# Five copies of window state moved from the decode turns into the projections of a decoder step

### Which function is being tuned?

```python
p = h @ w_in                                        # (1024, 3072): q, k, v of both attentions
k_past = jnp.take(cache_k_sb, page_table, axis=0)   # 16 pages of 128 rows for each of 8 sequences
v_past = jnp.take(cache_v_sb, page_table, axis=0)
o_sb_s = sb_sample(qa_s, ka_s, va_s, k_past, v_past, sb_logit_bias)
kc = jnp.concatenate([state_k_win, kd_s], axis=1)   # (8, 2048 + 4, 8 heads, 64)
vc = jnp.concatenate([state_v_win, vd_s], axis=1)
...
return (..., kc[:, n_buf + T - keep_s:], vc[:, n_buf + T - keep_s:])
```

### What was edited?

Five of the sixteen state copies are issued by GpSimd at the start of its part of the projections' stage, after a wait for four low parts of weights (those of groups 0 and 1). The eleven at the start of the prompt's attention stay; the decode turns issue none. Which rows are copied is the same.

```diff
             def rows_out(tile, prompt, sample, name, ready, value):
...
+            pool.wait_ge(sem("w_low"), 4)
+            move_state(pool, 1)
             flat = "b (t p) h d -> p (b t) (h d)"
...
-        MOVES = (11, 0, 0, 0, 1, 1, 1, 1, 1)
+        MOVES = (11, 5)
 
         def move_state(pool, turn):
             for n in range(sum(MOVES[:turn]), sum(MOVES[:turn + 1])):
...
                 pool.tensor_copy(q_b, q_wide[:, :, b:b + 1, :].rearrange("p c o n -> p (c o) n"))\
                     .then_inc(sem("q_b_ready"), 1)
-                if b >= 1 and 3 + b < len(MOVES):
-                    move_state(pool, 3 + b)
```

### Where does the old version spend its time?

The page is one execution under the profiler, slowest core; times in us unless marked ns, Lnnn a source line. Parts: engine busy times, 40 slices in busy tenths (PEclk is TensorE's granted clock), DMA queues, the critical chain, the costliest instruction groups (busy, mean ns, idle before and its releaser), DMA issues.

```text
span 2472.3 us, 37860 instructions
## 1 busy us (share of the span) xinstructions
PE 2304.7 (93%) x12921; PEld 1901.2 (77%) x12921; DVE 1549.5 (63%) x3167; ACT 942.2 (38%) x1432; POOL 393.3 (16%) x370
## 2 busy tenths in 40 slices
PE   7998988998999798999899889999999999999996
PEld 7997765666566446985577688999989899999895
DVE  4352331333444434678998778777777777777777
ACT  3225542444444512223355633333333333333332
POOL 0001000000000000000000044333333333333320
PEclk9999987889999898999999999999999999999998
DMA  4226977877766621203254699999999999999982
GB/s 130 87 88 224 332 237 271 275 263 263 267 207 209 196 66 37 83 21 106 92 197 178 243 333 342 317 313 315 314 313 311 316 315 311 312 313 313 311 294 78
DMA packets 224111, 568.20 MB, mean 230 GB/s; under 512 B 18065, under 2 KB 96466, under 8 KB 221330
## 3 DMA queue, kind: packets, MB, share of 16 engines
q1 hardware_dynamic: 174994, 327.75, 40.2%
q0 software_dynamic: 49024, 239.23, 27.6%
HBM read 528.24 MB, written 105.12 MB: 256 GB/s over the span
## 4 chain that ended last, share of the span: by engine, by line
PE 79%; DVE 8%; DMA 4%; ACT 3%; SPq 3%; issue 2%; POOL 0%; ACTq 0%; DVEq 0%
PE psum L2065 20%; PE psum L2056 16%; PE psum L405 7%; PE psum L1560 5%; PE psum L1839 5%; PE psum L2046 3%; DMA sample<-in_cache_v_sb_dram 3%; PE psum L1862 3%; PE psum L1420 3%; PE psum L1001 3%; PE psum L1055 2%; PE psum L991 2%; PE psum L1073 2%; PE psum L1023 1%; SPq L926 1%
## 5 line engine op out<-in xcount | busy, mean ns | idle before, releaser
L2065 PE MATMUL psum<-expert_parts 128*128 128x512 f32 x2304 | 550.3, 394 | 0.8 <-DVE expert_parts L2184 0.8
L2065 PEld LDWEIGHTS psum<-expert_parts 128*128 128x128 f32 x2304 | 426.7, 188 | 87.3 <-DVE expert_parts L2184 1.8
L2056 PE MATMUL psum<-h_parts,expert_parts 128*128 128x384 f32 x2304 | 444.5, 341 | 2.9 <-DVE expert_parts L2179 1.5
L2056 PEld LDWEIGHTS psum<-h_parts,expert_parts 128*128 128x128 f32 x2304 | 403.0, 189 | 10.9 <-issue 1.8
L2126 ACT ACTIVATE expert_parts<-peer 128x1024 fp32r<-128x1024 f32 x128 | 135.8, 1061 | 358.9 <-PE psum L2065 332.8
L2179 DVE TENSOR_TENSOR expert_parts<-psum,expert_parts 128x512 fp32r<-128x512 f32 x192 | 132.8, 692 | 147.2 <-ACT expert_parts L2120 147.2
L2222 DVE SCALAR_TENSOR_TENSOR kept<-experts,kept 128x1024 f32<-128x1024 f32 x160 | 205.0, 1281 | 8.3 <-DMA experts<-in_peer_v_dram,kept 3.0
L2031 POOL DMA_INDIRECT experts<-in_peer_v_dram,kept x160 | 192.6, 1204 | 70.5 <-issue 47.5
L1839 PE MATMUL psum<-h_whole,gate_table 128*128 128x384 f32 x512 | 180.6, 497 | 10.5 <-ACT gate_table L1891 10.5
L1331 DVE TENSOR_TENSOR sample_parts<-sample,sample_parts 128x512 fp32r<-128x512 f32 x128 | 85.5, 690 | 166.9 <-ACT sample_parts L1184 166.5
L405 PE MATMUL psum<-projection_parts 128*128 128x256 f32 (+1 forms) x1440 | 174.5, 283 | 3.8 <-DVE projection_parts L511 3.8
(11 more groups left out here) (281 smaller groups left out, 3287.1 us busy)
## 6 DMA issues: line engine op xcount, KB each, us to landing
peer<-in_peer_v_dram SPq DMA_DIRECT2D x128, 512.0 KB, 5.0
peer<-in_peer_u_dram SPq DMA_DIRECT2D x96, 512.0 KB, 5.4
sample<-in_cache_k_sb_dram SPq DMA_DIRECT2D x128, 256.0 KB, 3.9
sample<-in_cache_v_sb_dram SPq DMA_DIRECT2D x128, 256.0 KB, 3.0
out_dram<-in_state_k_win_dram POOLq DMA_DIRECT2D x8, 4088.0 KB, 54.4
out_dram<-in_state_v_win_dram POOLq DMA_DIRECT2D x8, 4088.0 KB, 41.2
gates_dram<-gate_table SPq DMA_DIRECT2D x12, 2048.0 KB, 7.3
experts<-gates_dram SPq DMA_DIRECT2D x32, 768.0 KB, 6.8
```

Source lines behind the costliest of these rows:

```text
L2056: last = pe.matmul(bank(6)[:, 0:ND], lhsT=u_t[s][:, a, k, :], rhs=h1_r[:, b, k, 0:ND], start=(k == 0 and n == 0), stop=(k == KD - 1 and n ...
L2065: last = pe.matmul(bank(2 * t + half), lhsT=weight[s][:, a, t * P:(t + 1) * P], rhs=v_r[s][:, b, half * 512:(half + 1) * 512], start=(firs ...
```

### How fast was the old version?

| what | value |
|---|---|
| time, median of 3 runs | 2478.3 us (2473.87 to 2479.03) |
| profiled execution, its time and its span | 2474.16 us, 2472.3 us |
| busy share of the span: PE, DVE, ACT, POOL | 93%, 63%, 38%, 16% |
| first and last L405 piece of the chain | 21.55 us, and to about 203 us |
| low parts of weight group 1 (L511) end | 28.56 us |
| weight halves of 512 KB (L330), issue to landing, min/median/max | 3.5/4.8/8.5 us |
| the 16 state copies (L570), first and last issue | 211.5 us, 627.5 us |
| length of the decode turns that begin at 497.0 and 619.4 us, a copy in each | 60.7 us, 58.0 us |
| the copies' time from issue to landing, min/median/max | 15.9/47.7/140.9 us |

### Did it help?

The kernel now needs 1.3% more time.

The changed kernel takes 2508.65 us (median of 4 runs, 2498.56 to 2513.87) against 2476.54 us: a ratio of 1.0127, 95% interval 1.0098 to 1.0156, or 32 us slower. Its profiled execution took 2513.87 us, the highest of the four, in a span of 2512.1 us; before it was 2474.16 us and 2472.3 us.

A forecast was written before the change was run, and what follows sets the result against it. PE was taken to bound the projections, with 480 matmuls in 59.22 us. From 2478.3 us, 32 of stall and 2 of lower clock were added and 14 of decode-turn gain subtracted: 2498 us, range 2482 to 2513.

The forecast's parts named there:

- upper end of the range: Projections: group 2's second half caught as well, 15 us more, giving 2513 us.
- Packet for packet: DMA queues: copy and weight packets pass one for one, two of each on every engine in 6 us.
- Which load is caught: Projections: group 2's loads slip through; of group 3's 64 packets per engine the copies let about 17 pass by 92 us.
- The size of the stall: Projections: group 3 ready near 98 us, PE wants it at 66 us, so 32 us of stall.
- The term for the clock: Projections, behind the stall: 2 us added for a lower clock.
- Who stalls: Projections: PE itself waits for group 3, counted from 0, which it wants at 66 us.
- The gain in the turns: Decode turns without copies: 12.2 us saved in four turns plus an estimated 2 for the first turn's copy, 14 us.
- The sum: Whole kernel: 2478.3 + 34 of cost in the projections - 14 of gain in the turns = 2498 us.
- The rival: Projections: queues share by bytes, weights arrive in time, only the turns' 14 us count, 2464 us; chance of faster 0.12.

### Why the prediction came out right, and where its terms were off

I had forecast 2498 us (2482 to 2513), 20 us above the 2478.3 us then known for the kernel before: 34 of cost in the projections less 14 of gain in the decode turns. The kernel takes 2508.65 us, 32 us over the kernel before (2476.54 us). Direction and mechanism were right; the cost came out larger (39.9 us in the trace) and the gain smaller (5.6 us in the traces), and both made the time longer than forecast. The time lies near the upper end of the range, but not for the reason that I gave for that end, a half of the third weight group caught as well. The main cause is that five state copies issued back to back in the projections keep packets of 64 KB in front of the weight loads' packets of 1 KB for 65 us. The DMA engines serve the two queues packet for packet (84 against 85 packets in 14 us, 4.45 MB against 0.09 MB), so a weight half that used to land in 4.8 us took 56.5 us, PE stood 36.2 us, and the projections ended 39.9 us later.

- **Packet for packet.** I read this from 6 us of one copy in a decode turn (33 packets against 31). It held for as long as loads waited beside the copies: 269 packets against 271 from 47 to 93 us. From 41 to 93 us 284 packets of the weights passed, 17.8 on each engine, where I had reckoned 17. With the copies cut into 4 KB packets it was 1024 against 1015, the weights got 68 GB/s instead of 6, and their longest load fell from 56.5 to 20.3 us. This agrees with what the Trainium skill states in "DMA: Bandwidth & Descriptors", section "Queues, rings and completion order": each DMA engine goes round between the queues that have work and changes over only at the end of a packet. How many descriptors the page puts into a packet is not seen here; the unit that was passed one for one is the packet that the profile counts, 1 KB for the weights (0.28 MB in 271).
- **Which load is caught.** Each weight group of 1 MB is loaded one group ahead. I said that the third group's load (group 2) would slip through and the fourth's be caught. So it was: the third was split into its high and low parts by 43 us, and the fourth's halves landed at 98 and 99.5 us.
- **The size of the stall.** I had 32 us plus 2 for a lower clock. Measured were 36.2 us of stall, 3.2 us in which the projections' matmuls (L407) were longer (177.7 us against 174.5), and a start 0.5 us later: 39.9. I had let the weights be split near 98 us; it was 101.9, because the five copies ran until about 94 us rather than 92 and the halves landed one behind the other after them. The term for the clock had the right cause and was 3.2 us instead of 2: the granted clock was 1.00 up to the stall, fell while PE stood still (0.56 in those 36.2 us), was 0.50 for the 5.4 us behind them, which is the lower of its two levels (1.2 GHz instead of 2.4), and was back at 1.00 from 109.5 us. Before, it was 1.00 from 60 us to the end of the stage.
- **Who stalls.** I let PE wait at the fourth group's start. It stopped one tile earlier, with the last of the third group's five tiles still to run, because ACT, which empties the four PSUM banks, stood in its own wait for the weights. Such a tile takes about 2.8 us at the full clock; behind the stall, at 0.50, this one took 5.4 (100.9 to 106.3 us). So the fourth group's matmuls began at 106.3 us, though its weights had been split at 101.9. My sum had nothing for this.
- **The gain in the turns.** I had 14 us, from turns of 62 us with a copy and 58 without. This term was oversized or unsure. With the five copies left out altogether the kernel took 2463.61 us against 2475.86, 12 us less with an interval of 5 to 17. But over the same five turns the profiled executions with copies took 300.7 and 296.8 us, and the four without them 296.4, 294.3, 290.7 and 291.1: 5.6 us in the mean, for the four copies that fell there, and no more than the 5.7 us by which the four without them differ among themselves. The fifth, for which I had added an estimated 2 us, fell into a turn of 44.1 us with it or without. I had taken a difference between turns of one execution as the copies' price, and turns without any copy take 56.6 to 61.7 us, the longest at a granted clock of 0.86, the shortest at 0.91. How large the gain is, between 5 and 17 us, stays open.
- **The sum.** 39.9 - 5.6 is 34 us, beside 32 measured (interval 24 to 39). Five more copies in the projections, with the turns left as they were, cost 27 us (interval 17 to 36) though the profiled execution shows 40.9 in that stage. Cost and gain alone, 1.06% and -0.45%, add up to less than the change's 1.27%. What closes that gap, in kernels whose runs lie 12 to 22 us apart, stays open.
- **The rival.** I had given a chance of 0.12 to queues that share by bytes, which would have left the projections unhurt (2464 us); 6 GB/s for the weights rules that out. Nor is it a lack of bandwidth in the stage: with one copy issued per weight group, the same bytes in the same stage, the projections ended 13.4 us late instead of 39.9, and the kernel took 2477.79 us against 2475.86, no difference clear of the noise.

### What carries over to other kernels?

Judge a background copy not by the bandwidth that the stage has free but by its packets against those of the loads that the stage waits for. The contiguous DRAM-to-DRAM copies went in packets of 64 KB here, and loads with packets of 1 KB had 6 GB/s until they were through. Put such copies where no load is due for as long as they take together; one at a time behind a load they did less harm here (13.4 us of the stage instead of 39.9), and cut into packets of 4 KB they left the loads 68 GB/s, but neither made the kernel faster than before; and look at which engine waits for the load, since one that also empties PSUM stops TensorE earlier than the missing data would.

### What I had not expected of the hardware

- Rows of 2 KB that could not be merged along their order went in packets of 4 KB, and GpSimd could put up only three such copies of 4088 KB: it stood 58.3 us before the fourth, where eleven copies of 64 KB packets had gone out half a microsecond apart in the kernel before. Its issues took 2.9 us each instead of 0.5. What limit it met, no run here shows.
- One copy per weight group was not safe either. A load held behind one copy delays the signal that sends the next, and two copies then meet: the longest landing was 25.1 us.
- Decode turns that do the same work differ by 5 us within one execution (56.6 to 61.7 us), at granted clocks from 0.86 to 0.94, and the shortest was not the one at the highest.
